# State space loop: c_powers and the copies of b written earlier in a round of VectorE

## The edit

In each round VectorE's instructions are put in another order. The first product into c_powers ("C") and the two copies of b come behind the first half grain of the round, and the addition that completes c_powers ("C_powers") behind the second, both ahead of the GELU's first step ("gelu_in"). Before, the copies stood behind gelu_in and three half grains, and both c_powers steps behind five. The number of half grains in a round stays 11. The programs of the other engines are as before.

```diff
--- before.py
+++ after.py
@@ -2254,6 +2254,21 @@
                     V.ts(C1, C1, sgn, MUL, -1.0, MUL).then_inc(*VR.step("C1", b_))
                     V.wait_ge(VR.after("C2", b_))
                     V.tt(tp4, bc(C2, m4, 2), over_c(Ai[:, :, gs], J + 1), MUL).then_inc(*VR.step("C2_powers", b_))
+                weave(V)
+                if b_ < NB:
+                    V.wait_ge(GR.after("kernel_zero"))
+                    if b_:
+                        V.wait_ge(PR.after("kernel", b_ - 1, 1))
+                        V.wait_ge(PR.after("y", b_ - 1))
+                    V.wait_ge(VR.after("C1", b_))
+                    V.tt(c4, bc(C1, m4, 2), over_c(Ar[:, :, gs], J + 1), MUL).then_inc(*VR.step("C", b_))
+                    for part in b_slots:
+                        V.cp(part, bc(bb1[:, gs, :], [P, GB, J // 2, SG], 2)).then_inc(*VR.step("b_slots", b_))
+                weave(V)
+                if b_ < NB:
+                    V.wait_ge(VR.after("C", b_))
+                    V.wait_ge(VR.after("C2_powers", b_))
+                    V.tt(c4, c4, tp4, ADD).then_inc(*VR.step("C_powers", b_))
                 if tile >= 0:
                     V.wait_ge(YBACK.after("y", tile))
                     V.wait_ge(VR.last())
@@ -2261,19 +2276,6 @@
                     V.stt(o4, o4, col("d", 2, tile), yg[:, tile, :].rearrange("p (i n) -> p n i", n=NS), MUL,
                           ADD).then_inc(*VR.step("gelu_in", tile))
                 weave(V, 3)
-                if b_ < NB:
-                    V.wait_ge(GR.after("kernel_zero"))
-                    if b_:
-                        V.wait_ge(PR.after("kernel", b_ - 1, 1))
-                    for part in b_slots:
-                        V.cp(part, bc(bb1[:, gs, :], [P, GB, J // 2, SG], 2)).then_inc(*VR.step("b_slots", b_))
-                weave(V, 2)
-                if b_ < NB:
-                    if b_:
-                        V.wait_ge(PR.after("y", b_ - 1))
-                    V.wait_ge(VR.after("C1", b_))
-                    own(V.tt(c4, bc(C1, m4, 2), over_c(Ar[:, :, gs], J + 1), MUL), "C", b_)
-                    V.tt(c4, c4, tp4, ADD).then_inc(*VR.step("C_powers", b_))
                 if tile >= 0:
                     V.wait_ge(SR.after("gelu_square", tile))
                     own(V.ts(g1, g1, 0.044715, MUL, 1.0, ADD))
```

## The computation

```python
ab = mag * (cos(li * dt) + 1j * sin(li * dt))          # the state's step, per group and state
bu = einsum('bsgc,gpc->bsgp', u, coef * b)              # input map
xs = associative_scan(combine, (ab, bu), axis=1)        # x[t] = ab * x[t-1] + bu[t]
y = einsum('bsgp,gcp->bsgc', xs_re, c_re) - einsum('bsgp,gcp->bsgc', xs_im, c_im)
y = gelu(y.reshape(bsz, seq, D_SSM) + d_skip * u)
return y * sigmoid(y @ w_glu + b_glu)
```

## The kernel as it stood

| | before |
|---|---|
| median of 3 runs | 3943.51 us (3941.85 to 3943.56) |
| profiled execution | 3936.32 us, span 3934.7 us |
| TensorE busy | 3770.2 us, 96% |
| VectorE busy | 1938.1 us, 49% |
| ScalarE busy | 1377.6 us, 35% |
| GpSimd busy | 352.2 us, 9% |
| chain that ended last | PE 86%, DVE 8%, ACT 3% |
| DVE c_powers L159 in that chain | 1% |

### One profiled run, no edit

The page is one execution under the profiler, slowest core; times in us unless marked ns, Lnnn a source line. Parts: engine busy times, 40 slices in busy tenths (PEclk is TensorE's granted clock), DMA queues, the critical chain, the costliest instruction groups (busy, mean ns, idle before and its releaser), DMA issues.

```text
span 3934.7 us, 45007 instructions
## 1 busy us (share of the span) xinstructions
PE 3770.2 (96%) x18372; PEld 2989.7 (76%) x18372; DVE 1938.1 (49%) x3381; ACT 1377.6 (35%) x2516; POOL 352.2 (9%) x363
## 2 busy tenths in 40 slices
PE   8999999999998999998999998999999999999999
PEld 6878777666786878777766686877878777787887
DVE  5453554333546453554333577456944445444432
ACT  4232332334325232332333333333233444443322
POOL 2211111000121211112000230000000000000000
PEclk9999999999899999999999899999999999999999
DMA  4111111111222111111111123533333433234443
GB/s 146 54 54 54 54 43 65 65 54 54 67 95 78 54 54 54 54 54 54 65 65 51 57 96 108 143 107 115 121 102 96 147 105 103 90 118 143 143 134 115
DMA packets 89742, 337.49 MB, mean 86 GB/s; under 512 B 25664, under 2 KB 26048, under 8 KB 57920
## 3 DMA queue, kind: packets, MB, share of 16 engines
q1 hardware_dynamic: 89536, 334.61, 25.6%
HBM read 303.12 MB, written 31.46 MB: 85 GB/s over the span
## 4 chain that ended last, share of the span: by engine, by line
PE 86%; DVE 8%; ACT 3%; DMA 1%; issue 1%; POOL 1%; SPq 0%; ACTq 0%; DVEq 0%; POOLq 0%
PE bank L151 85%; DVE weights_lo L159 2%; PE bank L154 1%; DVE mix L159 1%; ACT weights_hi L192 1%; DVE t L176 1%; DVE c_powers L159 1%; POOL mix L159 1%; DVE blocks L167 0%; DMA ld_bc<-in_bc 0%; ACT t L192 0%; DVE xlo L159 0%; ACT L192 0%; DVE mix L176 0%; DVE blocks L159 0%
## 5 line engine op out<-in xcount | busy, mean ns | idle before, releaser
L151 PE MATMUL bank<-xhi,weights_hi 128*128 128x512 f32 x3072 | 1281.7, 417 | 56.9 <-DVE weights_lo L159 32.5
L159 DVE TENSOR_TENSOR weights_lo<-weights,weights_hi 128x512 fp32r<-128x512 f32 x976 | 692.4, 713 | 1146.8 <-ACT weights_hi L192 1143.2
L151 PE MATMUL bank<-xhi,weights_lo 128*128 128x512 f32 x3072 | 1207.2, 393 | 0.0
L151 PE MATMUL bank<-xlo,weights_hi 128*128 128x512 f32 x3072 | 1203.1, 392 | 0.0
L192 ACT ACTIVATE weights_hi<-weights 128x512 fp32r<-128x512 f32 x976 | 610.4, 629 | 1065.3 <-PE bank L151 1061.4
L151 PEld LDWEIGHTS bank<-xhi,weights_hi 128*128 128x128 f32 x3072 | 582.5, 190 | 196.1 <-issue 49.7
L151 PEld LDWEIGHTS bank<-xhi,weights_lo 128*128 128x128 f32 x3072 | 579.1, 189 | 128.4
L151 PEld LDWEIGHTS bank<-xlo,weights_hi 128*128 128x128 f32 x3072 | 582.2, 190 | 102.9 <-issue 7.2
L151 PEld LDWEIGHTS bank<-mix 128*128 128x128 f32 x1792 | 235.0, 193 | 52.5 <-ACT mix L192 13.8
L151 PE MATMUL bank<-mix 128*128 128x128 f32 x1792 | 239.6, 277 | 26.4 <-POOL mix L159 13.5
L159 DVE TENSOR_TENSOR mix<-mix,bank 128x512 f32<-128x512 f32 x232 | 157.9, 682 | 111.9 <-PE bank L151 108.4
(11 more groups left out here) (388 smaller groups left out, 4196.1 us busy)
## 6 DMA issues: line engine op xcount, KB each, us to landing
weights<-in_wide SPq DMA_DIRECT2D x244, 1024.0 KB, 4.8
blocks<-in_narrow SPq DMA_DIRECT2D x20, 512.0 KB, 4.4
spill<-cos SPq DMA_DIRECT2D x36, 256.0 KB, 2.0
spill<-sin SPq DMA_DIRECT2D x36, 256.0 KB, 2.0
head<-spill SPq DMA_DIRECT2D x32, 256.0 KB, 3.7
gate<-spill SPq DMA_DIRECT2D x32, 256.0 KB, 2.7
x_scratch<-mix SPq DMA_DIRECT2D x16, 256.0 KB, 5.7
ld_bc<-in_bc SPq DMA_DIRECT2D x16, 256.0 KB, 3.1
```

The lines of the kernel that those rows point to most:

```text
L151: return Nothing() if self.e is None else self.e.matmul(o, lhsT, rhs, start=start, stop=stop)
L159: return Nothing() if self.e is None else self.e.tensor_tensor(o, a, b, op)
```

## Measured

The kernel now needs 0.7% less time.

| | before | after |
|---|---|---|
| median | 3942.68 us (4 runs, 3938.7 to 3943.56) | 3911.85 us (4 runs, 3910.83 to 3913.97) |
| ratio | 1 | 0.993, 95% interval 0.9914 to 0.9945 |
| profiled execution | 3936.32 us, span 3934.7 us | 3913.97 us, span 3912.4 us |
| TensorE busy | 3770.2 us | 3765.1 us |
| VectorE busy | 1938.1 us | 1937.9 us |

The account below looks back on a forecast made before the run. TensorE was taken to bound the stage: 18.2 us of waits for c_powers plus 6.4 us of low clock make 24.6, less one or two for new waits, about 23.5 us gained; forecast 3920 us, 8 in 10 between 3915 and 3928.

Parts of the forecast that it names:

- what bounds the loop: State space loop: TensorE bounds the stage, working through five half grains of weights, then the kernel products, in each of eight rounds.
- that the wait goes: Loop rounds: with C_powers earlier on VectorE, TensorE's wait for c_powers, 3.2 us at most, should just vanish.
- TensorE's 18.2 us of waiting as the prize: Whole loop: TensorE idles 18.2 us for c_powers over eight waits, all counted as gain.
- both kinds of round: Rounds with waits of 1.45 or 2.75 us: C_powers just in time in the tighter, over a microsecond spare in the other.
- the clock as a second term: Kernel products behind c_powers waits: four of eight rounds pay about 1.6 us more at low clock, 6.4 us together.
- the deduction: Loop: one or two us taken off the 24.6 us gain for new short waits, leaving about 23.5 us.
- new short waits behind the later square: Loop: ScalarE now makes a high part only behind the later square, costing TensorE one or two us.
- one or two splits with a wait for ScalarE: VectorE ahead of C_powers: weight splits and the wait for ScalarE, 0.87 us before one, leave its path with GELU's 1.15 us step.
- the prediction's sum: Tighter round: taking out 1.15 plus 0.69 us and some tenths of wait moves C_powers' end from 2924.02 to near 2922.2.
- the tighter round: Round with a 1.45 us wait: C_powers would end near 2922.2, TensorE ready at 2922.62.
- The rival told with the prediction: Every round: delayed square holds up ScalarE's high parts and copy, TensorE waits 3 us at low clock, 3948 us; slower: 0.02.

## Afterwards

### Why the prediction was right, and where its account of the wait was not

**The main cause.** TensorE is the engine that bounds the state space loop, and in each of eight rounds it stopped for c_powers, 18.2 us in all. VectorE could write c_powers only behind a split of weights for which TensorE itself had first to end a grain. The change writes it ahead of that split, and TensorE stopped once, for 0.7 us. With the waits went the stretches at the low clock behind them and the restarts: the products right behind the wait took 58.2 us in all before and 49.5 us after. From TensorE's arrival at the first kernel products to the last products with the states the loop went from 191.80 to 165.89 us, 25.9 us less; the median of the kernel fell from 3942.68 to 3911.85 us, ratio 0.993 (0.9914 to 0.9945). The forecast of 3920 us, within 3915 to 3928, had 23.5 us of gain; the ratio, taken on the time that it started from, gives 3915.9 us, the median alone lies 3 us below the range.

**Right: what bounds the loop, and that the wait goes.** The prediction took TensorE's 18.2 us of waiting as the prize and held that c_powers would be ready in time in both kinds of round. It was, with 0.72 us to spare in a round that begins in mid grain and 2.05 us in one that begins at a whole grain. The forecast had 0.4 us and over one.

**Right: the clock as a second term.** It was forecast as 6.4 us, four slow rounds at 1.6 us, from one slow and one fast round in the trace. The granted clock was 0.67 or 0.68 in the kernel products behind the four waits of 2.75 us or more and 1.00 behind the four of 2.40 us or less; after the change it was 1.00 across the loop. Putting waits back at the new place with three more writes of the same product cost 22.4 us of waiting and 11.9 us more in the products, 34 us together, as the measured times have it. The clock's two levels are 1.2 and 2.4 GHz, 0.50 and 1.00 in the windows; 0.67 is a stretch that holds both. With a wait of 4.86 us ahead the products began at 0.50. Behind a wait of 2.75 us they began at 1.00, the clock fell within the first microsecond, stayed at 0.50 for about 3 us and rose again before the 32 products were done. The Trainium skill, "TensorE: Matmul & The Clock Gate", section "HAM oscillation — how this bites in real kernels", tells of a kernel whose matmuls restart at half clock after each wait for a transfer. The traces here agree with it for the longer waits only: no wait of 1.9 us or less brought the low clock.

**Under-sized: this term and the deduction.** 6.4 us were forecast; 8.7 us were measured in the products behind the wait, 8.4 us in TensorE's busy time over the loop. From the start of one round's products to TensorE's readiness for the next, a slow round took 24.1 us, a fast one 22.47 us, and a round without a wait 22.19 us: 1.6 us a round is the clock, as forecast, and 0.28 us in each of seven rounds, 2 us in all, is what it costs TensorE to stop and start again at any wait. That was left out. One or two us were also taken off for new short waits behind the later square, and none came (the one wait that is left, 0.7 us, is in a round without a square). So 23.5 us were forecast, and 25.9 us came out in the loop.

**Wrong: why c_powers was late.** The prediction said that the GELU's first step, 1.15 us, and one or two splits with a wait for ScalarE stood in front of it, and added up their durations. The splits and their wait were part of it. The GELU's own 1.15 us were not: in all eight rounds VectorE stood idle, 0.18 to 1.84 us, behind the step and ahead of the last split. Put back ahead of C_powers in the new order, the step cost one wait of 0.24 us and the loop 0.6 us. Moved alone, but still ahead of C_powers, it made nothing faster (ratio 1.0004, 0.9994 to 1.0013), and the wait for c_powers grew from 18.2 to 20.4 us, since ScalarE's square came later and held up the high part. No run moved it alone to behind C_powers in the old order. By the trace that would have been worth an estimated half a microsecond, the square's share of the chain in the last round.

What held c_powers was a chain through three engines: TensorE ends a grain and so frees a weight buffer, ScalarE fills its high part (0.64 us, behind a copy of 0.49 us in one round and a copy and the square, 1.01 us, in another), VectorE its low part (0.69 us), and only then come the two steps of c_powers (1.35 us each). With the hand-overs it is 4.11 us long, against the 1.36 or 2.72 us of work that TensorE had left. This gives waits of 2.75 and 1.39 us, those of the trace in six rounds. With one link of it, the first product, moved ahead, and all else still ahead of C_powers, the wait fell from 18.2 to 9.1 us and the kernel was 0.37% faster (0.25 to 0.5%). The change moves both steps ahead of the split that waits for TensorE's grain, the last one of the round.

That the prediction's sum came out on the right side is in part luck. Without the step's 1.15 us it would have left the tighter round about 0.7 us late, at 2923.3 against 2922.62 us; with the step put back there, C_powers was only 0.24 us late in such a round, and in the kernel after it had 0.72 us to spare. Leaving the chain gained C_powers more than the durations in front of it add up to.

The Trainium skill, "PSUM — Partial Sum Buffer", section "Engine vs sequencer instructions", says that VectorE's queue is strict first in, first out. The trace agrees: c_powers' first product needed nothing from the split of 2895.11, and started at 2895.72, right behind it.

**The rival told with the prediction** was that the later square would hold up ScalarE's high parts and make TensorE wait 3 us a round. This mechanism exists: with the GELU's step moved alone, the square came at 2895.65, the high part behind it at 2896.18, and the wait of that round went from 2.75 to 3.49 us. After the full change the same delay hits only splits behind C_powers, and TensorE waits for none of them.

**What stays open.** By the ratio the kernel gained 22 to 34 us, and 25.9 us of it are seen in the loop. The two profiled executions differ by 22.3 us in span, with 1.54 us lost ahead of the loop where the programs are the same and about 2 us behind it, where TensorE's wait for a transfer was 0.4 us longer and brought the low clock. Whether a part of the medians' 30.8 us comes from outside the loop is not settled; executions of the kernel before spread over 13 us. Nor is it settled what, beside the length of a wait, decides whether the clock falls.

### What to carry to other kernels

When an engine that is half idle is late with something, don't add up what stands ahead of it in its queue: follow back which wait ended last, and through which engines. If the chain goes back to the very engine that waits, its lateness is fixed by the length of the chain against the work left, and only links taken out of the chain, or moved ahead of the hand-over, shorten it. Count a wait of TensorE at more than its length: here eight waits of 18.2 us in all came with 8.7 us of slower products.

### What was not expected of the hardware

A wait cost TensorE about 0.28 us a round beside its length, where the clock did not fall (22.47 against 22.19 us a round), and as much behind 1.39 us as behind 0.60 us. And the length of the wait alone does not settle whether the clock falls. Over the 5.2 us from the start of the products it was 0.50 to 0.72 behind all waits of 2.75 us and more, and 1.00 behind all of 1.9 us and less. In between it went either way: 2.04, 2.09 and 2.40 us left it at 1.00, but with the GELU's step moved alone the products behind a wait of 2.13 us stood at 0.67 (5.20 us for 32 rows). So it was with the wait for a transfer behind the loop: 1.96 us left the clock at 1.00 in the kernel before, and 2.38 us in the kernel after and 2.25 us with the first product moved alone brought it to 0.50 within 3 us.
